# State-space scan: the negative rows and the mask leave TensorE's accumulation, VectorE completes the exponents

**Profiler page.** The page is one execution under the profiler, slowest core; times in us unless marked ns, Lnnn a source line. Parts: engine busy times, 40 slices in busy tenths (PEclk is TensorE's granted clock), DMA queues, the critical chain, the costliest instruction groups (busy, mean ns, idle before and its releaser), DMA issues.

```text
span 3206.5 us, 58918 instructions; the slowest of 8 cores (3182.6 to 3206.5 us)
## 1 busy us (share of the span) xinstructions
PE 2846.6 (89%) x17758; PEld 1456.7 (45%) x18074; DVE 1795.3 (56%) x3826; ACT 1365.8 (43%) x3261; POOL 1309.2 (41%) x1834
## 2 busy tenths in 40 slices
PE   4957778999999998999999998999999998998977
PEld 2434434555445544554345544554445544554433
DVE  4645538664287546774287535774287536764231
ACT  2534415543266433654165433654265433643131
POOL 1046540365504662165504662165504662165511
PEclk9976689999999999999999999999999999999989
DMA  9976674886553345433553344533553354343533
GB/s 190 233 142 129 129 172 160 178 201 167 178 184 126 125 153 174 167 120 113 184 183 127 119 159 164 171 126 103 193 184 126 120 162 147 131 145 126 190 124 140
DMA packets 83283, 494.23 MB, mean 154 GB/s; under 512 B 10256, under 2 KB 10768, under 8 KB 34960
## 3 DMA queue, kind: packets, MB, share of 16 engines
q1 hardware_dynamic: 75312, 435.32, 39.8%
q0 software_dynamic: 7664, 55.12, 11.3%
HBM read 466.59 MB, written 79.45 MB: 170 GB/s over the span
## 4 chain that ended last, share of the span: by engine, by line
PE 66%; DVE 11%; issue 9%; DMA 6%; ACT 4%; POOL 2%; DVEq 0%; SPq 0%; ACTq 0%; POOLq 0%
PE psf L497 43%; PE psf L719 12%; DMA yp<-s_xb 2%; DVE s_xs_all L1360 2%; DMA s_wsl<-wb_gat 2%; PE psf L780 2%; PE psf L776 2%; PE psf L777 1%; PE psf L635 1%; DMA s_wsl<-w_ada 1%; PE psf L505 1%; PE psf L804 1%; DVE s_HD L1430 1%; DMA s_wsl<-wb_so 1%; POOL s_xg L1807 1%
## 5 line engine op out<-in xcount | busy, mean ns | idle before, releaser
L497 PE MATMUL psf<-s_uT,s_wsl 128*128 128x512 bf16 x3499 | 808.8, 389 | 55.0 <-DMA s_wsl<-wb_gat 18.8
L497 PEld LDWEIGHTS psf<-s_uT,s_wsl 128*128 128x128 bf16 x3584 | 355.4, 100 | 488.5 <-issue 102.3
L719 PE MATMUL psf<-s_wsl,s_HD 128*128 128x512 bf16 x1973 | 476.7, 384 | 5.6 <-issue 2.0
L497 PE MATMUL psf<-s_VT,s_wsl 128*128 128x512 bf16 x1962 | 468.9, 380 | 7.1 <-DVE s_VT L1233 2.7
L1807 POOL TENSOR_TENSOR s_xg<-s_xs_all,s_wts 128x256 bf16<-128x256 bf16 x256 | 164.9, 644 | 626.1 <-DVE s_wts L1583 625.6
L1829 POOL TENSOR_TENSOR s_zs_all<-s_ybf,s_zs_all 128x256 bf16<-128x256 bf16 x256 | 176.6, 690 | 466.0 <-DVE s_ybf L1616 465.7
L1597 DVE TENSOR_TENSOR s_Mg<-s_E,psf 128x512 bf16<-128x512 f32 (+1 forms) x264 | 177.2, 671 | 310.6 <-ACT s_E L1152 309.1
L1152 ACT ACTIVATE s_E<-psf 128x512 f32<-128x512 f32 (+1 forms) x264 | 154.5, 585 | 383.2 <-PE psf L780 379.6
L719 PEld LDWEIGHTS psf<-s_wsl,s_HD 128*128 128x128 bf16 x2048 | 196.9, 99 | 200.4 <-issue 10.1
L497 PEld LDWEIGHTS psf<-s_VT,s_wsl 128*128 128x128 bf16 x2048 | 193.9, 98 | 201.1 <-issue 7.6
L990 ACT ACTIVATE s_HD<-psf,s_colp 128x512 f32<-128x512 f32 x256 | 195.8, 782 | 209.2 <-PE psf L497 165.4
(11 more groups left out here) (270 smaller groups left out, 4599.2 us busy)
## 6 DMA issues: line engine op xcount, KB each, us to landing
s_wsl<-wb_xbc SPq DMA_DIRECT2D x56, 1024.0 KB, 6.0
s_wsl<-wb_up SPq DMA_DIRECT2D x56, 1024.0 KB, 5.1
s_wsl<-wb_dn SPq DMA_DIRECT2D x56, 1024.0 KB, 4.9
s_xb<-xp SPq DMA_DIRECT2D x64, 512.0 KB, 4.1
s_wsl<-wb_z SPq DMA_DIRECT2D x28, 1024.0 KB, 5.9
s_wsl<-wb_gat SPq DMA_DIRECT2D x28, 1024.0 KB, 6.9
s_wsl<-wb_so SPq DMA_DIRECT2D x28, 1024.0 KB, 7.8
x_scr<-s_xb SPq DMA_DIRECT2D x32, 512.0 KB, 7.1
```

What stands on the lines that cost most here:

```text
L497: inst = e.matmul(out, lhsT=l, rhs=r, start=(i == 0), stop=(i == n - 1))
L719: inst = e.matmul(bank[j][0:nt, 0:512], lhsT=HD_[:, fc, o:o + nt], rhs=state["W"][:, kk, :], start=(fc == 0), stop=(fc == 31))
```

**Timings so far.**

- median of 3 runs: 3244.08 us (3223.04, 3244.08, 3310.95)
- the profiled execution's own time: 3207.55 us
- its span (slowest core; all 8: 3182.6 to 3206.5): 3206.5 us
- mean granted TensorE clock, slowest core: 0.950
- TensorE matmul busy: 2846.6 us (89%)
- VectorE busy: 1795.3 us (56%)
- ScalarE busy: 1365.8 us (43%)
- GpSimd busy: 1309.2 us (41%)

**Reference program.**

```python
xr = x * dt[..., None]
a_cs = cumsum(dt * a)
seg = a_cs[:, :, :, None] - a_cs[:, :, None, :]
decay = exp(where(causal, seg, -inf))
cb = einsum('bclgn,bcsgn->bclsg', cr, br)
y_diag = einsum('bclsg,bclsgj,bcsgjp->bclgjp', cb, decay, xr)
decay_to_end = exp(a_cs[:, :, -1:] - a_cs)
states = einsum('bclgn,bclgj,bclgjp->bcgjpn', br, decay_to_end, xr)
```

**Modification.** The matmuls with maskneg and with negsel go. The four matmuls with possel, which spread each head's running sum over all partitions, now write the bank alone and are issued one item ahead. A small table nb = ln(dt) - (running sum) is made once a tile. VectorE adds nb of the key to each head's 128 columns, caps the result at 80 and writes it to SBUF, also one item ahead; ScalarE takes the exponential in place. Since exp(… + ln dt) holds dt, the product x·dt on GpSimd goes, and TensorE reads xs_all itself. The mask is multiplied onto the scores (128x128) by VectorE into cbm, ahead of the product Mg.

```diff
             def scores(k):
-                b = bank_at(4, ("cb", T, k), ("Mg", T, k))
+                b = bank_at(4, ("cb", T, k), ("cbm", T, k))
                 e.matmul(b[0:nt, 0:nt], lhsT=q.BT[g][:, o:o + nt], rhs=q.CT[g][:, o:o + nt], ...)
-                b = bank_at(5, ("seg", T, k), ("E", T, k))
-                e.matmul(bv, lhsT=ident_b[0:nt, 0:nt], rhs=maskneg[0:nt, 0:nt].unsqueeze(1).broadcast_to([nt, 4, nt]), start=True, stop=False)
-                e.matmul(bv, lhsT=q.Pt[:, j * 128:j * 128 + nt], rhs=negsel[:, g * 4:(g + 1) * 4].unsqueeze(2).broadcast_to([96, 4, nt]),
-                         start=False, stop=False)
-                for hh in range(4):
-                    inst = e.matmul(b[0:nt, hh * 128:hh * 128 + nt], lhsT=possel[...], rhs=q.Pt[...], start=False, stop=(hh == 3))
+            def head_rows(k):
+                b = bank_at(5, ("seg", T, k), ("cap", T, k))
+                pe.wait_ge(S["Pt"], at("Pt", q.ti))
+                for hh in range(4):
+                    inst = e.matmul(b[0:nt, hh * 128:hh * 128 + nt], lhsT=possel[...], rhs=q.Pt[...], start=True, stop=True)
+                inst.then_inc(S["seg"], mark("seg", T, k))
...
             def outputs(k):
-                    e.matmul(..., lhsT=Mg[0:nt, hh, 0:nt], rhs=xg[0:nt, 2, hh * 64:(hh + 1) * 64], ...)
+                    e.matmul(..., lhsT=Mg[0:nt, hh, 0:nt], rhs=q.xs[0:nt, j, g * 256 + hh * 64:g * 256 + (hh + 1) * 64], ...)
...
+            head_rows(0)
             for i in range(K + 1):
                 if i < K:
                     scores(i)
+                if i + 1 < K:
+                    head_rows(i + 1)
...
 # ScalarE
+                e.activation(out=q.nb[...], in_=q.dtb[...], func=AF.Ln, bias=TINY).then_inc(S["lnb"], ...)
...
-                    e.activation(out=ev, in_=sv, func=AF.Exp).then_inc(S["E"], mark("E", T, i))
+                    act.wait_ge(S["cap"], at("cap", T, i))
+                    e.activation(out=ev, in_=ev, func=AF.Exp).then_inc(S["E"], mark("E", T, i))
...
 # VectorE
+                e.tensor_tensor(out=q.nb[...], in0=q.nb[...], in1=bank[b0][...], op=ALU.subtract).then_inc(S["nb"], ...)
...
+            def capped(k):
+                dve.wait_ge(S["seg"], at("seg", T, k))
...
+                if k >= 2:
+                    dve.wait_ge(S["Mg"], at("Mg", T, k - 2))
+                for hh in range(4):
+                    inst = e.tensor_scalar(out=Er[k % 2][0:n_, hh * 128:hh * 128 + n_], in0=bank[5][0:n_, hh * 128:hh * 128 + n_],
+                                           scalar1=q.nb[0:n_, j, 4 * g + hh:4 * g + hh + 1], scalar2=CAP, op0=ALU.add, op1=ALU.min)
+                inst.then_inc(S["cap"], mark("cap", T, k))
...
             def masked(k):
+                dve.wait_ge(S["cb"], at("cb", T, k))
+                e.tensor_tensor(out=cbm[0:n_, 0:n_], in0=bank[4][0:n_, 0:n_], in1=U_f[0:n_, 0:n_], op=ALU.mult).then_inc(S["cbm"], ...)
                 dve.wait_ge(S["E"], at("E", T, k))
...
-                e.tensor_tensor(out=Mr[k % 2][...], in0=ev, in1=bank[4][...].unsqueeze(1).broadcast_to([n_, 4, n_]), op=ALU.mult)
+                e.tensor_tensor(out=Mr[k % 2][...], in0=ev, in1=cbm[...].unsqueeze(1).broadcast_to([n_, 4, n_]), op=ALU.mult)
...
+            capped(0)
             for i in range(K + 2):
                 if i < K:
                     masked(i)
+                if i + 1 < K:
+                    capped(i + 1)
                 if i >= 2:
                     normed(i - 2)
...
 # GpSimd
-                for qi, src in enumerate((q.wts[...], rhead[...], q.dtb[...])):
+                for qi, src in enumerate((q.wts[...], rhead[...])):
```

More of the change, by code:

```diff
@@ L103 @@
 NX = 4
+CAP = 80.0
+TINY = 1.0e-37
 def build_once(known, n_ptiles, do_sample):
@@ L160, in build_once @@
     U_f = sb([128, 128], F32, "U_f")
-    maskneg = sb([128, 128], BF16, "maskneg")
     possel = sb([96, 32], BF16, "possel")
-    negsel = sb([96, 32], BF16, "negsel")
     colp = sb([128, NCOL], F32, "colp")
@@ L196, in build_once @@
     Mr = ring(2, [128, 4, 128], BF16, "Mg")
-    xgr = ring(3, [128, 3, 256], BF16, "xg")
+    xgr = ring(3, [128, 2, 256], BF16, "xg")
+    cbm = sb([128, 128], F32, "cbm")
     t256 = sb([128, 256], F32, "t256")
@@ L270, in build_once @@
         t.ygv = xs_all[:].rearrange("p j (f t) -> p j f t", t=128)
-        t.Pt, t.dtx, t.dtb, t.da, t.eacs, t.cdB, t.dtend, t.wts = Pt[:, :], dtx, dtb, da, eacs, cdB, dtx, wts
+        t.Pt, t.dtx, t.dtb, t.da, t.eacs, t.cdB, t.dtend, t.wts, t.nb = Pt[:, :], dtx, dtb, da, eacs, cdB, dtx, wts, da
         t.ssg, t.rg = sm["ssg"], sm["rg"]
@@ L281, in build_once @@
     smp.dtx, smp.dtb, smp.da, smp.eacs, smp.cdB, smp.wts = (sv_(i) for i in range(6))
-    smp.dtend = smp.dtx
+    smp.dtend, smp.nb = smp.dtx, smp.da
     smp.ssg, smp.rg = s_sm[:, 192:200].unsqueeze(1), s_sm[:, 200:208].unsqueeze(1)
@@ L744, in scan_and_mlp @@
                 b0, b1, c1, c2 = (6, 7, 32, 0) if q is smp else (4, 5, 128, 0)
-                b = bank_at(b0, ("cs", T), ("dif", T))
+                b = bank_at(b0, ("cs", T), ("nb", T))
                 dv = q.da[0:nt, 0:nj, :]
@@ L762, in scan_and_mlp @@
             T = t1.ti
+            def head_rows(k):
+                q, j, g = t1.items[k]
+                nt, o = q.subs[j], q.offs[j]
+                b = bank_at(5, ("seg", T, k), ("cap", T, k))
+                pe.wait_ge(S["Pt"], at("Pt", q.ti))
+                for hh in range(4):
+                    inst = e.matmul(b[0:nt, hh * 128:hh * 128 + nt], lhsT=possel[:, g * 4 + hh:g * 4 + hh + 1].broadcast_to([96, nt]),
+                                    rhs=q.Pt[:, j * 128:j * 128 + nt], start=True, stop=True)
+                inst.then_inc(S["seg"], mark("seg", T, k))
             def scores(k):
@@ L770, in scores @@
                     pe.wait_ge(S["sil"], at("sil", T, 31))
-                b = bank_at(4, ("cb", T, k), ("Mg", T, k))
+                b = bank_at(4, ("cb", T, k), ("cbm", T, k))
                 e.matmul(b[0:nt, 0:nt], lhsT=q.BT[g][:, o:o + nt], rhs=q.CT[g][:, o:o + nt], start=True, stop=True).then_inc(S["cb"], mark("cb", T, k))
-                b = bank_at(5, ("seg", T, k), ("E", T, k))
-                pe.wait_ge(S["Pt"], at("Pt", q.ti))
-                bv = b[0:nt, 0:512].rearrange("p (h l) -> p h l", l=128)[:, :, 0:nt]
-                e.matmul(bv, lhsT=ident_b[0:nt, 0:nt], rhs=maskneg[0:nt, 0:nt].unsqueeze(1).broadcast_to([nt, 4, nt]), start=True, stop=False)
-                e.matmul(bv, lhsT=q.Pt[:, j * 128:j * 128 + nt], rhs=negsel[:, g * 4:(g + 1) * 4].unsqueeze(2).broadcast_to([96, 4, nt]),
-                         start=False, stop=False)
-                for hh in range(4):
-                    inst = e.matmul(b[0:nt, hh * 128:hh * 128 + nt], lhsT=possel[:, g * 4 + hh:g * 4 + hh + 1].broadcast_to([96, nt]),
-                                    rhs=q.Pt[:, j * 128:j * 128 + nt], start=False, stop=(hh == 3))
-                inst.then_inc(S["seg"], mark("seg", T, k))
             def outputs(k):
@@ L787, in outputs @@
                 Mg, xg = Mr[k % 2], xgr[k % 3]
-                pe.wait_ge(S["xg"], at("xg", T, k, 2))
+                pe.wait_ge(S["xg"], at("xg", T, k, 1))
                 pe.wait_ge(S["Mg"], at("Mg", T, k))
+                if q is not smp:
+                    pe.wait_ge(S["tte"], at("tte", T, 3, (len(t1.subs) - 1) // 2))
                 b = bank_at(6, ("y", T, k), ("ybf", T, k))
@@ L792, in outputs @@
                 for hh in range(4):
-                    e.matmul(b[0:nt, hh * 64:(hh + 1) * 64], lhsT=Mg[0:nt, hh, 0:nt], rhs=xg[0:nt, 2, hh * 64:(hh + 1) * 64],
+                    e.matmul(b[0:nt, hh * 64:(hh + 1) * 64], lhsT=Mg[0:nt, hh, 0:nt], rhs=q.xs[0:nt, j, g * 256 + hh * 64:g * 256 + (hh + 1) * 64],
                              start=False, stop=(hh == 3))
@@ L1092, in scan_and_mlp @@
                 if T:
-                    act.wait_ge(S["xg"], at("xg", T - 1, lk0, 2))
+                    act.wait_ge(S["wts"], at("wts", T - 1))
                 e.activation(out=q.dtb[0:nt, 0:nj, :], in_=q.dtx[0:nt, 0:nj, :], func=AF.Ln, bias=1.0).then_inc(S["dtL"], mark("dtL", Q_))
@@ L1116, in scan_and_mlp @@
                     S["P0"], mark("P0", Q_))
+                e.activation(out=q.nb[0:nt, 0:nj, :], in_=q.dtb[0:nt, 0:nj, :], func=AF.Ln, bias=TINY).then_inc(S["lnb"], mark("lnb", Q_))
                 act.wait_ge(S["dif"], at("dif", Q_))
@@ L1355, in yg_evict @@
             if q is not smp:
-                dve.wait_ge(S["xg"], at("xg", t.ti, t.k_of[(q.ti, j, half * 4 + 3)], 2))
+                dve.wait_ge(S["xg"], at("xg", t.ti, t.k_of[(q.ti, j, half * 4 + 3)], 1))
+                dve.wait_ge(S["y"], at("y", t.ti, t.k_of[(q.ti, j, half * 4 + 3)]))
             dve.wait_ge(S["ygt"], at("ygt", q.ti, j, half))
@@ L1555, in scan_and_mlp @@
                     dve.wait_ge(S["csT"], at("csT", T - 1))
-                    dve.wait_ge(S["xg"], at("xg", T - 1, lk0, 2))
```

(28 more changed lines are left out.)

**Estimate beforehand.** TensorE was taken to bound the scan, with VectorE bounding its early half after the change. Gains of 45 and 10 us less a loss of 34 gave about 20 us off 3244, rounded to 3220 us, range 3150 to 3300.

**After the run.** Run time went up by 1.8%.

The changed kernel took 3295.85 us (median of 4 runs, 3289.65 to 3480.98), the kernel before 3257.39 us beside it (4 runs). The ratio is 1.0175, with a 95% interval of 1.0096 to 1.0253: slower, by 1 to 2.5%. The two profiled executions show 3292.53 us after and 3207.55 us before, and their cores spans of 3275.9 and 3192.9 us in the mean, 83 us or 2.6% apart: the kernel before ran slower beside the changed one (3223.04 to 3310.95 us) than in its profile.

What follows compares the result with a forecast made beforehand.

Steps and rivals of the forecast that it cites:

- TensorE bounds the scan: Scan stage, about 150 us of each tile's 385 us: TensorE 47.3 and 46.6 us busy of 50, clock near 1.
- its relief is 0.44 us an item: Mask and negative-row matmuls go from each scan item: 0.44 us on TensorE, 98 us over 224 items of seven tiles.
- an item takes 4.61 us: Scan stage: length of one item before the change, of which the two removed matmuls are 0.44 us.
- the new work is 1.3 us an item: VectorE in the scan: four 128x128 additions with cap and one mask product, estimated from a 0.26 us row.
- the wait for the exponential absorbs part of the new work: VectorE in the scan: a wait of 23.6 us for 27 items disappears, as the cap is one item ahead.
- the early half turns to VectorE at 4.9 us an item, a loss of 34 us: Early half of the scan stage: VectorE goes from 3.6 to 4.9 us an item, losing 0.3 on 112 items.
- the late half keeps its whole gain, 45 us: Late half of the scan stage: VectorE at 3.5 us against TensorE's 4.17, gain of 0.4 on 112 items.
- the first scan gains 10 us: First tile's 40 items, clock 0.76, TensorE 31 of 40 us busy: 10 us of gain, called a guess.
- The strongest way to the other side: VectorE, unable to overlap, holds all 224 items at 4.9 us plus 0.2 bubbles: 3355 us; milder 3280; slower 0.12.

**Why the prediction was wrong.**

The main cause is the amount of VectorE work. The change takes two matmuls of 512 columns off TensorE for each scan item and gives VectorE five operations of 128 columns: four that add nb and cap, and the mask product into cbm. Without the four caps (their sum and limit left out of the exponent) and with the four spread matmuls beside their own item's scores, as before the change, the kernel took 0.9765 [0.9672, 0.9858] of the time before. With four operations like the caps added on VectorE, into a tile that nobody reads, it took 1.0156 [1.0086, 1.0227]. That is 3.9% for 256 times 1.1 us of VectorE, and with it the scans are within some 2 us of the changed kernel's in total. The measured change is 1.0175 [1.0096, 1.0253], and the forecast was 3220 us, a gain of 24 us on 3244.

A scan is the 32 items of one tile (40 in the first), and its first half holds the MLP's up projections. Over the eight scans the forecast gave the first scan 10 us less, the first halves 34 us more, the second halves 45 us less and the rest nothing, 21 us less in all. The traces have 21.7 more, 59.3 more, 16.1 less and 17.7 more, 83 us more in all.

Point by point:

- **That TensorE bounds the scan, and that its relief is 0.44 us an item: right where VectorE has room.** Without the caps and with the spreads beside their scores a middle scan went from 148.2 to 138.7 us. The second halves gained 43.1 us in all, 0.41 us an item; the first halves 21.6 us, 0.19 us an item, with VectorE 86% busy there.
- **That an item takes 4.61 us: a little short.** That was the distance from one item to the next, at one place. In the first halves the mean was 536.8/112 = 4.79 us, and a tile, scan and rest, takes about 360 us, not 385.
- **That the new work is 1.3 us an item: right.** In the first halves of the middle scans VectorE's busy time went from 58.3 to 78.1 us for 16 items, 1.24 us each. A cap was four to 1.03 us from start to start, 0.26 us each, with 0.28 us of busy time. The Trainium skill (Vector Engine (DVE) Microarchitecture Reference, 5.2 Measured stream behaviour) has about 1.04 ns a column and 75 ns an instruction for built-in operations; an estimate from these figures is 0.21 us for 128 columns. The trace's 0.26 to 0.28 us stands.
- **That the wait for the exponential absorbs part of the new work: wrong for the half that mattered.** Over a middle scan VectorE waited 32.7 us for it, but only 4.4 us of them in the first half.
- **That the early half turns to VectorE at 4.9 us an item, a loss of 34 us: right in mechanism, too small.** VectorE's busy time there is 78.1/16 = 4.88 us, as forecast. But the item takes 84.6/16 = 5.29 us. The step that failed took an engine's busy time for the length of the item. VectorE is 92% busy, not 100%; in program order it still waits for TensorE and ScalarE. The loss is 59.3 us.
- **That the late half keeps its whole gain, 45 us: wrong.** It kept 16.1 us. The same step failed: VectorE's average there (55.1 of 70.1 us) leaves room, but the work is uneven. Every fourth item it also has an eviction of 1.21 us, which frees a bank that TensorE needs, and the caps stand ahead of it. TensorE idled 2.60 us at one of them; its idle time in these halves rose from 3.3 to 7.4 us a scan. With one operation of 0.68 us in place of the four caps these halves were 19.5 us shorter, so they too pay for VectorE's amount.
- **That the first scan gains 10 us: wrong in sign.** It lost 21.7 us. TensorE is 75% busy there and not the bound, so a relief of TensorE buys nothing: putting the two matmuls back into the changed kernel moved this scan by 0.3 us. Without the caps it took 191.4 to 193.9 us, against 193.1 before and 214.8 after. The four spare operations alone cost 14.9 us of that. VectorE is not full there either (about 159 of 215 us), and TensorE waited 33.9 us for the cap that frees bank 5, so how the rest of the loss comes about was not isolated.
- **A term that the sum lacked: the starts of the scans.** Outside the scans 17.7 us were added. With one bank for the exponents and the spread one item ahead, the second item's spread waits until VectorE has capped the first, and at a scan's start VectorE gets to that late:

```profile
1394.21 0.22 PE L783 MATMUL psf<-s_bc 128*128 128x128 bf16 x1
1396.53 0.38 PE L771 MATMUL psf<-s_Pt,s_possel 96*128 96x128 bf16 x4 [2.11 <-DVE s_E L1605]
1396.76 2.69 PE L498 MATMUL psf<-s_VT,s_wsl 128*128 128x512 bf16 x8
```

  These 2.11 us stand at the start of each scan from the second on, in every core, 14.8 us in all. The eight matmuls behind it take 2.69 us where 1.89 is usual; the granted clock from 1396 to 1400 us is 0.71, against 1.00 in the 4 us before. With the spreads beside their scores and the spare operations, the time outside the scans was 1943 us, against 1966.7. With one wide operation for the four caps, spreads still ahead, the same wait was 1.7 us and the time outside 1957.8. That this wait is all of the 17.7 us was not shown.
- **The strongest way to the other side**, every item held at 4.9 us plus bubbles for 3355 us, was the right mechanism, in half of the items.

Two rivals were tried. The first is the place of the caps. Moving caps and spreads behind the evictions and results cut TensorE's wait for the cap from 94 to 17 us, and the kernel took 3331.76 us, in one execution: the waits moved to other lines. With the four operations ahead of cbm (the spare ones), behind Mg (the changed kernel) or behind the results, the first halves took 594.8, 596.1 and 600.4 us, so there the amount counts and the place hardly does. The second halves took 503.3, 498.4 and 533.6 us, so there a bad place costs on top. The second rival is the clock. TensorE at half clock rose from 317 to 405 us a core, but with TensorE's old work put back the first half of a middle scan kept its 85 us with a clock of 0.98 instead of 0.96; the clock follows the waits. In the first scan the mean granted clock went from 0.65 to 0.62, but it was 0.62 too in the kernel without caps and with the spreads beside their scores, which took 193.9 us there; so that loss is not the clock's.

**What to carry to other kernels.**

Before work moves from a bounding engine to one that is 77% busy in the same lockstep, add it to that engine's busy time in each half of the stage, and where the sum comes near the item's length expect the item at that sum plus the idle share that stays (8% in the first halves here), not at the larger of the two averages. Count operations, not columns: four of 128 columns cost 1.1 us, one of 512 columns 0.68 us, and in this kernel that took 73 us off the scans and brought the ratio to 0.9986. That one operation took a minimum where the four add and cap, so it shows the price and is not a replacement. A producer moved one item ahead on a single buffer waits for that buffer's reader: with the spreads ahead and ScalarE as reader, TensorE stood 182 us in one core, and putting them back beside their own item's scores was worth 96 us in the first halves.

**What the runs showed of the hardware.**

The product that writes Mg became slower with the same shape. With its second input in PSUM it took 671 ns in the mean and never over 690; with both inputs in SBUF it took 839 ns in the mean, 768 in the median and up to 2286 ns:

```profile
L1597 DVE TENSOR_TENSOR s_Mg<-s_E,psf x264: 201/687/690, 198.8 to 2939.5; 128x512 bf16<-128x512 f32 x128, 16x64 bf16<-16x64 f32 x4
```

```profile
L1620 DVE TENSOR_TENSOR s_Mg<-s_E,s_cbm x264: 212/768/2286, 197.1 to 3024.6; 128x512 bf16<-128x512 f32 x128, 16x64 bf16<-16x64 f32 x4
```

That is 44 us of VectorE over the kernel, unpriced in the forecast. It is also in the kernel without caps and with the spreads beside their scores, ratio 0.9765 (median 717 ns, up to 2533 ns). GpSimd's product of xs_all and wts into xg, the same in both kernels, rose from 644 to 792 ns in the mean. Whether the two engines slow each other in SBUF was not isolated.
